# Bias rows by ScalarE's queue, and the recurrence's entry gate with its tiles in PSUM banks

**Trace summary.** One profiled execution on the slowest core, in us unless ns is written; L12 is line 12 of the kernel. 1 busy time (PEld: TensorE's weight loads), 2 busy tenths in 40 slices (PEclk: granted clock), 3 DMA queues, 4 the chain that ended last, 5 costly groups with the idle time before them and its releaser, 6 DMA issues.

```text
span 2706.8 us, 46961 instructions
## 1 busy us (share of the span) xinstructions
PE 2552.1 (94%) x18466; PEld 2075.7 (77%) x18466; DVE 1366.5 (50%) x2022; ACT 889.5 (33%) x1420; POOL 1126.6 (42%) x659
## 2 busy tenths in 40 slices
PE   8788899999899998999998899999999988999998
PEld 6565688887687876888876688888887767788886
DVE  3554873355504258553367655666669963321112
ACT  4323422223623334222244333333333334332231
POOL 4433554444544445444443423232334335444442
PEclk9899999999999999999998899999999999999999
DMA  4410222222220212322222111111122212232231
GB/s 156 94 40 17 85 94 97 98 93 94 78 94 24 71 48 79 100 93 97 98 73 73 56 34 39 43 41 34 34 74 92 83 57 91 88 100 94 94 101 54
DMA packets 56624, 203.19 MB, mean 75 GB/s; under 512 B 6800, under 2 KB 7480, under 8 KB 56464
## 3 DMA queue, kind: packets, MB, share of 16 engines
q1 hardware_dynamic: 54288, 196.37, 21.9%
q0 software_dynamic: 1344, 3.68, 0.8%
q10 hardware_dynamic: 832, 0.82, 0.1%
HBM read 197.17 MB, written 3.67 MB: 74 GB/s over the span
## 4 chain that ended last, share of the span: by engine, by line
PE 79%; DVE 9%; issue 4%; ACT 4%; POOL 2%; DMA 2%; DVEq 0%; SPq 0%; ACTq 0%; POOLq 0%
PE banks L1845 21%; PE banks L1846 21%; PE banks L1847 21%; PE banks L2298 9%; DMA bias_rows<-sb_brow 1%; PE banks L2348 1%; PE banks L2064 1%; DVE banks L1632 1%; ACT sb_pa L639 1%; PE banks L2047 1%; POOL sb_pa L1719 1%; DVE sb_x L1100 1%; PE banks L1978 1%; PE banks L2026 1%; PE banks L2022 1%
## 5 line engine op out<-in xcount | busy, mean ns | idle before, releaser
L1692 POOL TENSOR_TENSOR sb_wl<-sb_raw,sb_wh 128x1024 fp32r<-128x1024 f32 (+1 forms) x366 | 885.7, 2423 | 1154.9 <-ACT sb_wh L458 1154.6
L1845 PE MATMUL banks<-sb_bh,sb_wh 128*128 128x512 f32 x2656 | 1060.5, 399 | 77.5 <-POOL sb_bl L1705 26.6
L1846 PE MATMUL banks<-sb_bl,sb_wh 128*128 128x512 f32 x2656 | 1045.7, 394 | 0.0
L1847 PE MATMUL banks<-sb_bh,sb_wl 128*128 128x512 f32 x2656 | 1044.5, 393 | 0.0
L1845 PEld LDWEIGHTS banks<-sb_bh,sb_wh 128*128 128x128 f32 x2656 | 504.3, 190 | 210.9 <-issue 52.8
L1847 PEld LDWEIGHTS banks<-sb_bh,sb_wl 128*128 128x128 f32 x2656 | 504.1, 190 | 110.1
L1846 PEld LDWEIGHTS banks<-sb_bl,sb_wh 128*128 128x128 f32 x2656 | 504.7, 190 | 107.2 <-issue 2.4
L458 ACT CAST sb_wh<-sb_raw 128x1024 fp32r<-128x1024 f32 (+1 forms) x366 | 376.8, 1032 | 535.2 <-PE banks L1847 530.7
L1020 DVE SCALAR_TENSOR_TENSOR sb_x<-sb_x,banks 128x512 f32 x72 | 49.5, 688 | 315.0 <-PE banks L1847 315.0
L2298 PEld LDWEIGHTS banks<-sb_m 64*64 64x64 f32 x5632 | 195.4, 134 | 16.5 <-issue 8.1
L2298 PE MATMUL banks<-sb_m 64*64 64x64 f32 (+1 forms) x5632 | 206.4, 229 | 0.5 <-DVE sb_w L1533 0.2
(11 more groups left out here) (332 smaller groups left out, 2589.6 us busy)
## 6 DMA issues: line engine op xcount, KB each, us to landing
sb_raw<-w SPq DMA_DIRECT2D x366, 512.0 KB, 3.4
sb_x<-xT SPq DMA_DIRECT2D x4, 512.0 KB, 6.7
out<-sb_x SPq DMA_DIRECT2D x4, 512.0 KB, 2.7
bias_rows<-sb_brow POOLq DMA_DIRECT2D x1, 1536.0 KB, 36.6
sb_pj<-pT POOLq DMA_DIRECT2D x2, 512.0 KB, 4.0
sb_t<-bias_rows POOLq DMA_DIRECT2D x1, 512.0 KB, 4.2
sb_sq<-bias_rows POOLq DMA_DIRECT2D x1, 512.0 KB, 4.8
sb_wm<-wm ACTq DMA_DIRECT2D x1, 288.0 KB, 3.0
```

The source lines that it names most:

```text
L1692: nc.gpsimd.tensor_tensor(wl[:, s, 0:cols], raw[:, s, 0:cols], wh[:, s, 0:cols].bitcast(F32), ALU.subtract).then_inc(lo_ready, 1)
L1845: nc.tensor.matmul(out, hi_a, hi_b, start=first, stop=False)
L1846: nc.tensor.matmul(out, hi_a, lo_b, start=False, stop=False)
L1847: return nc.tensor.matmul(out, lo_a, hi_b, start=False, stop=last)
```

**Starting point.**

| | before |
|---|---|
| median of three runs | 2711.13 us |
| the profiled execution's own time | 2708.64 us |
| its span | 2706.8 us |
| TensorE busy (matmul) | 2552.1 us, 94% |
| VectorE busy | 1366.5 us, 50% |
| ScalarE busy | 889.5 us, 33% |
| GpSimd busy | 1126.6 us, 42% |
| TensorE's share of the chain of waits | 79% |

**Task.**

```python
bias = rel_bias[_t5_bucket(jnp.maximum(dist, 0))]          # sliding-window attention, 8 heads
...
gate = jax.nn.sigmoid(x @ ple_w_gate[i] + ple_b_gate[i])   # end of each of the two layers
x = x + gate * (p[i] @ ple_w_proj[i])
...
h = _rmsnorm(x, norm_mix_g)                                # entry of the second block
proj = h @ w_in
dh = _token_shift(h) - h
xw = h + dh * mu_lora[0]
xa = h + dh * mu_lora[1]
xg = h + dh * mu_lora[2]
w_log = -jax.nn.softplus(-(w0 + jnp.tanh(xw @ w1) @ w2)) - DECAY_OFFSET
a = jax.nn.sigmoid(a0 + (xa @ a1) @ a2)
g = jax.nn.sigmoid(xg @ g1) @ g2
```

**Patch.** The write of the bias rows and the reads of them move from GpSimd's queue to ScalarE's, at places earlier in the program; ScalarE waits for the write before it issues the reads. In the gate of both layers the sigmoid and its product are kept in PSUM banks 6 and 5 instead of SBUF, and the running sum of squares in bank 7. The scaling of a low-rank panel becomes one VectorE instruction instead of 16 or 8. At the entry of the recurrence a copy of the inverse norm, the normalised chunks and the low-rank tiles lie in banks; the low parts of the chunks move from GpSimd to VectorE; and the second low-rank tile (the gate's) is finished behind the first decay instead of ahead of it.

```diff
                         act.wait_ge(panel_done, w.p + 1)
-                        nc.scalar.activation(sq[:, 0, :], psum[:, b, :], ACT.Sigmoid,
+                        nc.scalar.activation(psum[:, 6, :], psum[:, b, :], ACT.Sigmoid,
                                              bias=pcol("ple_b", j + NC * layer)).then_inc(bank_free[b], 1)
                         act.wait_ge(xn_ready, j + x0 + 1)
                         if j:
...
@@ -667,6 +667,9 @@
                         act.wait_ge(panel_done, w.p + 1)
                         nc.scalar.copy(lat[:, c, :], psum[:, b, :]).then_inc(bank_free[b], 1)
                         square(c, w.g)
+                    if q == 3:
+                        act.wait_ge(brow_ps, 1)
+                        act.dma_start(scratch.ap(), brow[:, :].unsqueeze(1).broadcast_to([8, P, SWA_F])).then_inc(brow_out, 16)
                     w.p += 1
                     w.g += 1
 
@@ -701,6 +704,10 @@
                 split(Idx(0, w.p + 3))
                 queries_and_key(3)
                 split(Idx(0, w.p + 3))
+                act.wait_ge(brow_out, 16)
+                for e in range(2):
+                    act.dma_start(bias[e], bass.AP(scratch, P - 1 + 4 * e * P * SWA_F,
+                                                   [[SWA_F - 1, P], [P * SWA_F, 4], [1, 2 * P]])).then_inc(bias_set, 16)
                 queries_and_key(4)
 
             def mla_in(grp):
...
@@ -814,34 +821,30 @@
             act.wait_ge(xn_ready, 16)
             act.dma_start(wm[:, :, :], A["wm"]).then_inc(wk_in, 16)
             act.dma_start(o64[:, :], A["o64"]).then_inc(wk_in, 16)
-            act.wait_ge(wk_set, 1)
             split(Idx(0, B2 + 3))
             rms_root()
 
             def h_high(c):
                 act.wait_ge(t_ready, NC * w.norm + c + 1)
-                nc.scalar.copy(bh[0][:, c, :], sq[:, c % 2, :]).then_inc(nhi_ready, 1)
+                nc.scalar.copy(bh[0][:, c, :], psum[:, 5 + 2 * (c % 2), :]).then_inc(nhi_ready, 1)
+            act.wait_ge(inverse_in, 1)
+            nc.scalar.copy(psum[:, 4, :], rs).then_inc(inverse_out, 1)
             h_high(0)
             h_high(1)
+            split(Idx(0, B2 + 4))
+            split(Idx(0, B2 + 5))
             act.wait_ge(lora_z, 1)
-            nc.scalar.activation(lw[0:64, :], la[0:64, :], ACT.Tanh)
-            nc.scalar.copy(lw[64:128, :], la[64:128, :]).then_inc(lora_t, 1)
+            nc.scalar.activation(psum[0:64, 6, :], la[0:64, :], ACT.Tanh)
+            nc.scalar.copy(psum[64:128, 6, :], la[64:128, :]).then_inc(lora_t, 1)
             act.wait_ge(lora_t, 1)
-            nc.scalar.copy(lh[0][:, :], lw).then_inc(lora_h, 1)
-            h_high(2)
-            split(Idx(0, B2 + 4))
-            h_high(3)
-            split(Idx(0, B2 + 5))
-            for c in range(4, NC):
+            nc.scalar.copy(lh[0][:, :], psum[:, 6, :]).then_inc(lora_h, 1)
+            for c in range(2, NC):
                 h_high(c)
             w.norm += 1
             split(Idx(0, B2 + 6))
+            act.wait_ge(wk_set, 1)
             w.p += 4
             w.g += 4
-            act.wait_ge(lora_z, 2)
-            nc.scalar.activation(rn, kkn, ACT.Tanh, scale=0.5).then_inc(lora_t, 1)
-            act.wait_ge(lora_z, 3)
-            nc.scalar.copy(lh[1][:, :], kkn).then_inc(lora_h, 1)
 
             p0, g0, m0 = w.p, w.g, w.mid
 
...
@@ -945,7 +948,11 @@
 
             decay_tanh(0)
             rate_tanh(0)
+            act.wait_ge(lora_z, 2)
+            nc.scalar.activation(rn, kkn, ACT.Tanh, scale=0.5).then_inc(lora_t, 1)
             decays(0)
+            act.wait_ge(lora_z, 3)
+            nc.scalar.copy(lh[1][:, :], kkn).then_inc(lora_h, 1)
             for c in range(NC):
                 pair(c)
             centred_square(NC - 1)
...
                 if c == 0:
-                    ins = nc.vector.tensor_copy(s1c, new)
+                    ins = nc.vector.tensor_copy(so_far, new)
                 else:
-                    ins = nc.vector.tensor_tensor(s1c, s1c, new, ALU.add)
+                    ins = nc.vector.tensor_tensor(s1c if c == NC - 2 else so_far, so_far, new, ALU.add)
                 ins.then_inc(rms_sq_used, 1)
                 dve.wait_ge(rms_sq_used, (NC - 1) * w.rms + c + 1)
 
...
                         dve.wait_ge(bank_free[b], g // 2 + 1)
-                        link(nc.vector.tensor_tensor(t2[:, 0, :], sq[:, 0, :], pj[:, j, :], ALU.mult))
-                        nc.vector.tensor_tensor(x[:, j, :], x[:, j, :], t2[:, 0, :], ALU.add).then_inc(xn_ready, 1)
+                        link(nc.vector.tensor_tensor(psum[:, 5, :], psum[:, 6, :], pj[:, j, :], ALU.mult))
+                        nc.vector.tensor_tensor(x[:, j, :], x[:, j, :], psum[:, 5, :], ALU.add).then_inc(xn_ready, 1)
                         dve.wait_ge(xnh_ready, j + x0 + 1)
                         nc.vector.scalar_tensor_tensor(bl[1][:, j, :], x[:, j, :], pcol("norm_mix", j), bh[1][:, j, :].bitcast(F32),
                                                        ALU.mult, ALU.subtract).then_inc(opnd_dve, 1)
...
                 dve.wait_ge(panel_in[s], q // SLOTS * 16 + 16)
-                for k in range(NC):
-                    if gains[0] == gains[1]:
-                        c = slice(k * P, k * P + P)
-                        last = nc.vector.tensor_scalar(raw[:, s, c], raw[:, s, c], pcol("mu_lora", gains[0] * NC + k),
-                                                       None, ALU.mult)
-                        continue
-                    for e in range(2):
-                        c = slice(k * P + 64 * e, k * P + 64 * e + 64)
-                        last = nc.vector.tensor_scalar(raw[:, s, c], raw[:, s, c], pcol("mu_lora", gains[e] * NC + k),
-                                                       None, ALU.mult)
-                last.then_inc(scaled, 1)
+                mu = PAR["mu_lora"][0]
+                if gains[0] == gains[1]:
+                    w_s = raw[:, s, :].rearrange("p (k n) -> p k n", k=NC)
+                    first = mu + gains[0] * NC
+                    factor = par[:, first:first + NC].unsqueeze(2).broadcast_to([P, NC, P])
+                else:
+                    w_s = raw[:, s, :].rearrange("p (k e n) -> p k e n", k=NC, e=2)
+                    factor = par[:, mu:mu + 2 * NC].rearrange("p (e k) -> p k e", e=2).unsqueeze(3).broadcast_to([P, NC, 2, 64])
+                nc.vector.tensor_tensor(w_s, w_s, factor, ALU.mult).then_inc(scaled, 1)
 
             def attention(kind, units, chunk0):
                 t0, g0 = w.t, w.g
...
                                     ALU.mult).then_inc(wk_set, 1)
-            rms_inverse()
+            dve.wait_ge(rms_sd, w.rms + 1)
+            nc.vector.reciprocal(rs, sd).then_inc(inverse_in, 1)
+            dve.wait_ge(inverse_in, 1)
+            w.rms += 1
 
             def normal(c):
                 if c >= 2:
-                    dve.wait_ge(opnd_pool, w.op + c - 1)
-                nc.vector.scalar_tensor_tensor(sq[:, c % 2, :], x[:, c, :], pcol("norm_mix", c), rs,
+                    dve.wait_ge(h_low, c - 1)
+                nc.vector.scalar_tensor_tensor(psum[:, 5 + 2 * (c % 2), :], x[:, c, :], pcol("norm_mix", c),
+                                               rs if c < 2 else psum[:, 4, :],
                                                ALU.mult, ALU.mult).then_inc(t_ready, 1)
+
+            def normal_low(c):
+                dve.wait_ge(nhi_ready, NC * w.norm + c + 1)
+                nc.vector.tensor_tensor(bl[0][:, c, :], psum[:, 5 + 2 * (c % 2), :], bh[0][:, c, :].bitcast(F32),
+                                        ALU.subtract).then_inc(h_low, 1)
 
             def lora_out(i, dst):
 
@@ -1418,25 +1433,27 @@
                 wait_tile(b, (w.g + i) // 2 + 1)
             normal(0)
             normal(1)
-            lora_out(0, la)
+            lora_out(0, psum[:, 6, :])
             lora_out(1, zr)
-            link(nc.vector.tensor_tensor(la, la, z[0][:, 0:T], ALU.add))
-            nc.vector.tensor_tensor(la, la, zr, ALU.subtract).then_inc(lora_z, 1)
-            normal(2)
+            link(nc.vector.tensor_tensor(psum[:, 6, :], psum[:, 6, :], z[0][:, 0:T], ALU.add))
+            nc.vector.tensor_tensor(la, psum[:, 6, :], zr, ALU.subtract).then_inc(lora_z, 1)
+            dve.wait_ge(inverse_out, 1)
+            for c in range(2, 6):
+                normal_low(c - 2)
+                normal(c)
             dve.wait_ge(lora_h, 1)
-            nc.vector.tensor_tensor(ll[0][:, :], lw, lh[0][:, :].bitcast(F32), ALU.subtract).then_inc(lora_l, 1)
-            for c in range(3, NC):
-                normal(c)
-            lora_out(2, rn)
+            nc.vector.tensor_tensor(ll[0][:, :], psum[:, 6, :], lh[0][:, :].bitcast(F32), ALU.subtract).then_inc(lora_l, 1)
+            normal_low(4)
+            lora_out(2, psum[:, 2, :])
+            normal(6)
+            normal_low(5)
             lora_out(3, zv)
```

(55 more changed lines are left out.)

**Predicted.** The prediction took TensorE, 94% busy, as the bound and its idle places as what can be won. Its terms summed to 15 + 9 + 11 = 35 us, giving 2676 us, range 2663 to 2692; faster 0.95.

**After the run.** The kernel now needs 1.6% less time.

The changed kernel takes 2667.64 us against 2711.82 (medians): the ratio is 0.9837, with a 95% interval of 0.9817 to 0.9856. One of the four executions of the changed kernel took 6403.04 us, which nothing here explains; the ratio and its interval leave it out, and the median of the other three is 2667.48 us. The profiled execution's span fell from 2706.8 to 2663.6 us, 43.2 us.

What follows compares the result with a forecast made beforehand.

Steps and rivals of the forecast that it cites:

- The bias rows: First latent attention: write issued some 40 us earlier from ScalarE lands in time; 13.5 us of waiting and about 1.5 for GpSimd's issues.
- The feared other side: Earlier write slows weights and ScalarE's splits, starving TensorE; VectorE becomes the gate's new limit; near 2718 us, slower 0.03.
- The gate of layer 1: Layer 1's gate: faster product and shorter scaling win back 6 of 9.3 us idle, plus 2 from the clock.
- The gate of layer 0: Layer 0's gate: the same change as in layer 1 was expected to win 1 us.
- The entry of the recurrence: Entry gate: low parts off GpSimd and gate's tile out of the way win 9 of 12.1 us waiting, 2 from clock.

**Why the prediction was right, and what in it was not.**

The forecast was 35 us, from 2711 to 2676 us; the kernel won 44.2 us by the medians and 43.2 in the traces. The main cause is that TensorE, busy for 94% of the time, stands idle less in four places: its idle time fell from 154.7 to 119.3 us, by 35.4, and all of that lies there (14.3 at the bias rows, 4.1 and 7.1 in the two gates, 9.9 at the entry). The other 7.8 us are busy time: the same matmuls ran at a granted clock of 0.985 instead of 0.978 in the mean over the span. Both together, the places won as follows: at the first latent attention's wait for the bias rows (16.0 us between the same matmuls of the two traces), at the ends of the two gates (6.1 and 8.8 us) and at the entry of the recurrence (12.8 us). That is 43.7 us; the rest of the kernel gives back 0.4 us in sum.

**The bias rows: right.** The prediction said that the write of 36.58 us, issued about 40 us earlier, would land before anyone needs it, and counted 13.5 us of waiting and 1.5 for its issue on GpSimd. The write was issued 42.65 us earlier (37.09 against 79.74) and had landed when ScalarE came to the reads at 74.77. With the rows alone put back on GpSimd the kernel took 2681.4 us, 13.8 more, with TensorE waiting 12.9 us in one piece. Between the traces of the kernel before and after it is 16.0 us, of which 1.1 were already there at 60 us, ahead of the first attention, from the first panels of the kernel, where the change does nothing. The feared other side, weights that come late beside the write, did not show: TensorE was busy for 42.0 of 42 us from 38 to 80 us with the DMA engines at 0.60. Nor did VectorE become the entry's new limit, the other half of that fear: TensorE's one wait for VectorE there is 0.2 us. Whether ScalarE's queue or only the earlier place of the write is needed, no run separates.

**The gate of layer 1: right, a little small.** The forecast was 6 us of idle time and 2 of clock. TensorE's idle time in the stretch fell from 9.1 to 2.0 us; the stretch became 8.8 us shorter, and the two panels behind it 1.3. With its product alone put back into SBUF the kernel took 2672.4 us, 4.7 more, and the gate's stretch was 5.9 us longer: the product is the larger part, as the prediction had it.

**The gate of layer 0: the step that failed.** The prediction gave it 1 us, without a working; the difference in pace, 5.55 us for a panel in the loop of ScalarE and VectorE against 5.45 of matmuls, gives about that over eight panels. The gate won 6.1 us, and with its product alone put back the kernel took 2673.2 us, 5.5 more. The mistake was to price a loop by its pace. ScalarE loses time to two table loads of 1.28 us inside the gate (two products start 8.54 us apart there), and TensorE does not see it, because two banks let it run ahead. Beside panels of 5.45 us, a loop of 5.55 does not catch up: set against the changed kernel matmul by matmul, the fourth product came 1.3 us late, the fifth 3.0, and the eighth and last 3.2. TensorE pays where it needs the loop's last output, and there the last product's own length counts as well, 1.6 us more than from a bank. The sum of the two, less about 0.5 us that the changed kernel has to spare, is about the wait of 4.1 us inside the next panel. Behind it the matmuls run 0.43 us apart instead of 0.23 for some 3 us, at the lower clock of 1.2 GHz (granted 0.50). The last product of the gate, before and after the change:

```profile
734.11 2.27 DVE L1185 TENSOR_TENSOR sb_t<-sb_sq,sb_pj 128x512 f32<-128x512 f32 x1 [0.85 <-ACT sb_sq L605]
```

```profile
714.88 0.70 DVE L1193 TENSOR_TENSOR banks<-banks,sb_pj 128x512 f32<-128x512 f32 x1 [2.35 <-ACT banks L605]
```

With the product in a bank the loop is about 4 us, the lag is made up within the gate (across the table loads and behind them the products start 6.76, 4.12, 5.44 and 5.44 us apart, the last two at the pace of the matmuls), and the wait is gone. The page of the profile shows only a stage that TensorE fills; the wait row at the stage's exit, one piece of 4.1 us, was there to be read.

**The entry of the recurrence: the sum right, the reason in part wrong.** The forecast was 9 of the 12.1 us of waiting and 2 from the clock. The two waits fell to 2.3 us, and the stretch is 12.8 us shorter, 1.3 of them the clock of its first two panels. But the prediction credited two things, the low parts' leaving GpSimd and the gate's tile out of the way, and the first does nothing here: with the low parts put back there, and the inverse norm still in a bank, the kernel took 2667.3 us, as fast as the changed one. That the sum came out is partly luck. Three things carry it. The gate's low-rank tile behind the first decay: put ahead of it again, 3.7 us more, and TensorE's wait for the decay is 5.5 us instead of 2.1. The banks: without them, everything else of the order as new, 4.2 us more than with them. And the rest of the order, the late low-rank tiles taken between the chunks and two panels split early, which no run isolates: by the traces, the new order without the banks brings the entry from 55.7 to 46.2 us, 9.5 us; less the 1.3 of the clock and the 3.7 of the tile's place, some 4 or 5 are left for it. These shares are rough, as the unchanged entry takes 42.4 to 44.1 us from trace to trace.

**Why a bank helps a product.** In the kernel before, VectorE's product with both operands in SBUF takes 0.68 us when GpSimd rests (twice, in the gate of layer 1) and ends 0.55 us after GpSimd's remainder when it starts beside one. One pair of the gate of layer 0 before (start, duration): GpSimd's remainder ends at 730.31, the product at 730.86.

```profile
727.92 2.39 POOL L1692 TENSOR_TENSOR sb_wl<-sb_raw,sb_wh 128x1024 fp32r<-128x1024 f32 x1 [3.15 <-ACT sb_wh L458]
```

```profile
728.57 2.29 DVE L1185 TENSOR_TENSOR sb_t<-sb_sq,sb_pj 128x512 f32<-128x512 f32 x1 [0.85 <-ACT sb_sq L605]
```

A pair of the same gate in the changed kernel, one panel earlier: the product runs wholly within the remainder and takes 0.70 us.

```profile
703.18 2.41 POOL L1714 TENSOR_TENSOR sb_wl<-sb_raw,sb_wh 128x1024 fp32r<-128x1024 f32 x1 [2.95 <-ACT sb_wh L458]
```

```profile
704.00 0.70 DVE L1193 TENSOR_TENSOR banks<-banks,sb_pj 128x512 f32<-128x512 f32 x1 [1.02 <-ACT banks L605]
```

The Trainium skill, SBUF — State Buffer, section "SBUF: two separate sides", states that VectorE and GpSimd share a port pair and that "The shared pair is an **exclusive lock**, not a bandwidth split"; it names VectorE's instructions with two SBUF inputs among those that take it against a GpSimd instruction that reads SBUF. By that rule, the traces agree: with one of the two inputs in a bank, 0.70 us beside GpSimd; with both in SBUF, 2.29.

**What stays open.** Layer 1 up to its gate is 2.7 us shorter (667.2 to 664.5), and the convolution 2.7 us longer (211.7 to 214.4), though the change touches neither. In both the granted clock differs at the same matmuls. At a softmax of layer 1 it rose from 0.83 to 1.00, behind the recurrence's last pair it fell from 1.00 to 0.83. First the kernel before, then the changed one (10 us each of nearly the same work):

```profile
853.00:863.00 10.00, 8.18 (x58) 6.71 (x58) 3.76 (x7) 1.70 (x3) 3.31 (x3) 0.83 0.01 2
...
1983.00:1993.00 10.00, 9.69 (x57) 7.94 (x58) 3.60 (x7) 4.50 (x6) 1.41 (x1) 1.00 0.05 14
```

```profile
831.00:841.00 10.00, 8.18 (x65) 6.37 (x65) 3.76 (x7) 1.65 (x3) 4.44 (x3) 1.00 0.01 2
...
1938.00:1948.00 10.00, 10.00 (x51) 8.06 (x51) 3.60 (x7) 3.58 (x5) 1.52 (x1) 0.83 0.05 14
```

The six kernels without a part of the change show both as well (663.5 to 664.5 us and 213.3 to 214.4 us), so it is not chance of one execution of the changed kernel; of the kernel before there is one trace only. What moves the clock there was not tried. The two cancel, and the sum above does not depend on them.

**What to carry to other kernels.**

A helper loop that runs at nearly the pace of the bottleneck engine can cost nothing in the middle of a stage and its whole lag at the exit, together with its own length; price it there, by the wait row behind the stage, and not by the difference in pace. Where VectorE and GpSimd work side by side, put one input of VectorE's two-input instructions into a PSUM bank where that loop sets the end: 0.70 us instead of 2.3 for 128x512. And a long DMA whose result is needed late belongs on the queue of an engine that has nothing to wait for at that point, as early as its source is ready (here the two were moved together).

**What the runs showed of the hardware that was not expected.**

With the two engines at it, GpSimd can lose too. At the entry its two remainders took 5.68 us beside VectorE's sums and products from SBUF, and 4.77 us beside those with one input in a bank; both of the longer ones began while a VectorE instruction with two SBUF inputs was still running. In the gate of layer 0, where GpSimd began first, its remainder took 2.39 us beside the product from SBUF and 2.41 beside the one from a bank, so there VectorE alone lost.

Moving eight 128x512 subtractions from GpSimd (about 1.3 us each there) to VectorE (0.69 from a bank) changed nothing in the end, 2667.3 against 2667.6 us, although both engines' schedules around them looked quite different.

The clock was lower in places that no change touched, as told above: 0.83 against 1.00 over nearly the same ten microseconds of matmuls behind the recurrence, with the same matmuls ahead of them in both kernels.
